# The gate third of w_ada multiplied between the sample steps, and weight casts described by rows of 1024 numbers

**Profile.** One profiled execution on the slowest core, in us unless ns is written; L12 is line 12 of the kernel. 1 busy time (PEld: TensorE's weight loads), 2 busy tenths in 40 slices (PEclk: granted clock), 3 DMA queues, 4 the chain that ended last, 5 costly groups with the idle time before them and its releaser, 6 DMA issues.

```text
span 1434.5 us, 43687 instructions; the slowest of 8 cores (1404.8 to 1434.5 us)
## 1 busy us (share of the span) xinstructions
PE 1109.7 (77%) x16232; PEld 908.1 (63%) x16232; DVE 955.4 (67%) x1904; ACT 773.3 (54%) x1583; POOL 193.8 (14%) x323
## 2 busy tenths in 40 slices
PE   6894265655635468799889989988989989988976
PEld 6893154544522347577777777767767867876865
DVE  0010144556452388889988888988888988988764
ACT  1000011212322486878778787778678777867452
POOL 0001013244310002120020111102002102001000
PEclk9996585665658689799999999999999999998978
DMA  9989823895414645156665665556665664663654
GB/s 230 196 202 161 165 69 47 124 125 104 119 31 146 203 122 186 56 168 200 202 199 183 191 206 184 192 156 207 193 185 179 207 207 131 218 220 107 194 161 170
DMA packets 134827, 234.81 MB, mean 164 GB/s; under 512 B 43002, under 2 KB 44347, under 8 KB 134060
## 3 DMA queue, kind: packets, MB, share of 16 engines
q1 hardware_dynamic: 130720, 210.68, 48.2%
q0 software_dynamic: 1152, 18.12, 10.2%
q10 hardware_dynamic: 2748, 3.21, 0.9%
HBM read 236.37 MB, written 31.85 MB: 187 GB/s over the span
## 4 chain that ended last, share of the span: by engine, by line
PE 55%; DVE 17%; issue 10%; DMA 7%; ACT 7%; SPq 2%; DVEq 1%; POOL 0%; ACTq 0%; POOLq 0%
PE pv L196 35%; PE pa L196 19%; DMA sb_stg<-wblk 3%; DVE sb_acc L188 2%; DVE sb_nd L178 2%; SPq L1610 2%; ACT sb_junk L205 1%; DMA sb_wf<-w_ada 1%; ACT L205 1%; DVE sb_gt L188 1%; DMA sb_XY<-n 1%; DMA sb_wr<-wblk 1%; PE pa L1790 1%; ACT sb_NN L205 1%; DVE sb_mg L178 1%
## 5 line engine op out<-in xcount | busy, mean ns | idle before, releaser
L196 PE MATMUL pv<-sb_hTp,sb_wr 128*128 128x256 bf16 x1584 | 202.9, 285 | 5.9 <-ACT sb_hTp L205 2.0
L196 PE MATMUL pa<-sb_hTp,sb_wr 128*128 128x256 bf16 x1552 | 193.0, 282 | 3.0 <-DMA sb_wr<-wblk 1.4
L196 PEld LDWEIGHTS pv<-sb_hTp,sb_wr 128*128 128x128 bf16 x1584 | 154.9, 102 | 38.8 <-issue 12.4
L196 PEld LDWEIGHTS pa<-sb_hTp,sb_wr 128*128 128x128 bf16 x1552 | 152.5, 101 | 31.1 <-issue 6.8
L205 ACT ACT_TABLE_LOAD x78 | 100.1, 1283 | 40.6 <-PE pa L196 12.3
L188 DVE SCALAR_TENSOR_TENSOR sb_acc<-sb_QKr,sb_pconv,sb_acc 128x256 f32<-128x256 f32 x192 | 103.9, 582 | 11.8 <-ACT sb_acc L205 1.8
L196 PE MATMUL pv<-sb_sT,sb_wf 128*128 128x17 f32 x384 | 82.4, 375 | 5.8 <-DMA sb_wf<-w_ada 5.1
L196 PEld LDWEIGHTS pv<-sb_sT,sb_wf 128*128 128x128 f32 x384 | 82.3, 333 | 6.0 <-issue 6.0
L205 ACT ACTIVATE sb_NN<-pa 128x512 bf16<-128x512 f32 (+1 forms) x102 | 53.8, 542 | 37.5 <-PE pa L196 36.6
L178 DVE TENSOR_TENSOR sb_TT<-sb_TT,pv 128x256 bf16<-128x256 bf16 x128 | 53.9, 421 | 23.4 <-DVE sb_TT L178 4.0
L196 PE MATMUL pv<-sb_wr,sb_mg 128*128 128x256 bf16 x512 | 60.1, 277 | 6.5 <-DVE sb_mg L178 6.3
(11 more groups left out here) (570 smaller groups left out, 2867.4 us busy)
## 6 DMA issues: line engine op xcount, KB each, us to landing
sb_wr<-wblk SPq DMA_DIRECT2D x272, 512.0 KB, 4.7
wblk<-wblk_in POOLq DMA_DIRECT2D x34, 512.0 KB, 13.2
sb_stg<-wblk SPq DMA_DIRECT2D x34, 512.0 KB, 8.4
sb_wf<-w_ada SPq DMA_DIRECT2D x24, 512.0 KB, 9.9
sb_xh<-xall SPq DMA_DIRECT2D x16, 512.0 KB, 6.7
sb_xp<-xall SPq DMA_DIRECT2D x16, 512.0 KB, 5.1
y<-sb_xp SPq DMA_DIRECT2D x16, 512.0 KB, 3.2
sb_HsR<-S SPq DMA_DIRECT2D x8, 256.0 KB, 17.4
```

Source lines behind the costliest of these rows:

```text
L196: return pe.matmul(out, lhsT=lhsT, rhs=rhs, start=start, stop=stop, skip_group_check=True)
```

**Old kernel.**

| | us |
|---|---|
| measured, median of three (lowest to highest) | 1428.42 (1424.63 to 1462.32) |
| the profiled execution's own time | 1435.53 |
| span of its slowest core | 1434.5 |
| TensorE busy | 1109.7 (77%) |
| VectorE busy | 955.4 (67%) |
| ScalarE busy | 773.3 (54%) |
| GpSimd busy | 193.8 (14%) |
| queue of the casts (q0): 1152 packets, 18.12 MB | 10.2% of 16 engines |

**Task.**

```python
def mixer_layer(x, c, ...):
    ada_shift, ada_scale, ada_gate = jnp.split(jax.nn.silu(c) @ w_ada + b_ada, 3, axis=-1)
    h = rmsnorm(x, g_norm) * (1.0 + ada_scale[:, None]) + ada_shift[:, None]
    p = h @ w_in
    ...                                   # RWKV-7 branch (y_a) and mLSTM branch (hb) from p
    merged = jax.nn.sigmoid(gl_a) * (out_a @ w_up_a) + jax.nn.sigmoid(gl_b) * (out_b @ w_up_b)
    x = x + ada_gate[:, None] * (merged @ w_out)
    return x, (...)                       # and all end states
```

**Patch.** The prologue multiplies 16 blocks of `w_ada` instead of 24. Each of the last eight (the gate) is loaded into the fifth ring buffer (`gs`) and multiplied (`ga`) at a place in the list of sample steps. `GTx` takes over that ring buffer's space at the end, and `gates` moves from the projection to behind the fifth RWKV step of the third head pair. The thresholds by which the casts are started are rescaled to 16 blocks. A cast's source and destination are described with the partition axis outermost, in rows of 1024 numbers. The place of `states` in the prompt's list is computed with one more bound.

```diff
-GATES = ((2, 1), (5, 2), (8, 3), (11, 4), (14, 5), (17, 6), (19, 7), (21, 8), (22, 9))
+GATES = ((1, 1), (3, 2), (5, 3), (7, 4), (9, 5), (11, 6), (12, 7), (14, 8), (15, 9))
...
-    k.GTx = k.Ho[:].rearrange("p s j -> p (s j)").rearrange("p (k t) -> p k t", t=128)
+    k.GTx = k.wf[4][:].rearrange("p (k t) -> p k t", t=128)
...
-    for blk in range(24):
+    for blk in range(16):
         pe.wait_ge(*m.at(f"wf{blk % NF}", blk))
...
-        if blk == 15:
-            pe_head(k)
+    pe_head(k)
...
+def pe_S_ga(k, n):
+    pe, m, RV = k.pe, k.m, k.RV
+    pe.wait_ge(*m.at("wf4", 16 + n))
+    pb = RV.fill(pe, "ga", n)[:, 0, 0:17]
+    ws = k.wf[4][:].rearrange("p (k n) -> p k n", n=128)
+    for kk in range(8):
+        i = mm(pe, pb, ws[:, kk, :], k.sT[:, kk, :], start=kk == 0, stop=kk == 7)
+    i.then_inc(RV.full, 1)
...
+def dve_S_ga(k, n):
+    v, V, RV = k.nc.vector, k.V, k.RV
+    pb = RV.take(v)[:, 0, 0:17]
+    ts(v, k.GT[:, n, :], pb, k.bgT[:, n:n + 1], None, ALU.add).then_inc(*V.frees(RV))
+    if n == 7:
+        v.wait_ge(*V.last)
+        cp(v, k.GTx.rearrange("p k (s t) -> p k s t", t=8), k.GT[:, :, 1:17].unsqueeze(3).to_broadcast([128, 8, 16, 8])).then_inc(*V.put("gT"))
...
-            g.dma_start(out=k.wblk[b0:b0 + n], in_=k.wblk_in[b0:b0 + n]).then_inc(*m.dma(f"cast{q}", i))
+            g.dma_start(out=k.wblk[b0:b0 + n].rearrange("b p c -> p b c"), in_=k.wblk_in[b0:b0 + n].rearrange("b p c -> p b c")).then_inc(*m.dma(f"cast{q}", i))
...
+def sp_S_ga(k, n):
+    sp, m = k.nc.sync, k.m
+    if n:
+        sp.wait_ge(*k.RV.filled("ga", n - 1))
+    sp.dma_start(out=k.wf[4][:], in_=k.w_ada[16 + n]).then_inc(*m.dma("wf4", 16 + n))
...
-    sp.wait_ge(*m.at('ada', 23))
+    sp.wait_ge(*m.at('ada', 15))
     sp_S_state(k, "S", 0)
...
-    order = [("sh",), ("vt",), ("r1", 0), ("shl",), ("gates",)]
+    order = [("sh",), ("vt",), ("r1", 0), ("shl",)]
...
-    return order + [it for _, _, it in both]
+    order += [it for _, _, it in both]
+    loads = [("g4",), ("r5", 0), ("r7", 0), ("r10", 0, 0), ("r3", 1), ("r5", 1), ("r7", 1), ("r10", 1, 0)]
+    for n, it in enumerate(loads):
+        order.insert(order.index(it) + 1, ("gs", n))
+    for n, it in enumerate(loads[1:] + [("r3", 2)]):
+        order.insert(order.index(it), ("ga", n))
+    order.insert(order.index(("r5", 2)) + 1, ("gates",))
+    return order
...
-    last = order.index(("Y", 4 * NS - 1))
+    last = max(order.index(("Y", 4 * NS - 1)), order.index(("mu", NS - 1, 1)))
```

More of the change, by code:

```diff
@@ L373, in memory_psum @@
     k.QV = Ring(nc, "prompt_dve", halves[1:])
-    k.ada = [v[1][:, 0:512], v[1][:, 512:1024], v[2][:, 0:512]]
+    k.ada = [v[1][:, 0:512], v[1][:, 512:1024]]
 def sl_(e):
@@ L477, in pe_S_sh @@
     pe_proj_fm(k, ((1, 7), (3, 9), (5, 11), (0,)), 13, "PSb")
-    pe.wait_ge(*m.at("gT"))
+    pe.wait_ge(*m.at("init"))
     pe.wait_ge(*m.at("sh0"))
@@ L1083, in dve_head @@
     tt(v, hT[:].rearrange("p k (s t) -> p k s t", t=8), hv, Bb, ALU.add).then_inc(*V.put("hT", 0))
[L1084 to L1087, removed]
 def dve_S_sh(k):
@@ L1679, in sp_samples @@
             sp_S_shl(k)
+        elif name == "gs":
+            sp_S_ga(k, *at)
         elif name == "cvs":
@@ L3021, in pe_program @@
     pe_prologue(k)
-    sample = {"gates": pe_S_gates, "sh": pe_S_sh, "vt": pe_S_vt, "shl": pe_S_shl, "r1": pe_S_r1, "r2": pe_S_r2, "r3": pe_S_r3, "r4": pe_S_r4, "r5": pe_S_r5, "r6": pe_S_r6, "r7": pe_S_r7, "r8": pe_S_r8, "r9": pe_S_r9, "r10": pe_S_r10, "r11": pe_S_r11, "r12": pe_S_r12, "tm": pe_S_tm, "qk": pe_S_qk, "cv": pe_S_cv, "cvs": pe_S_cvs, "if": pe_S_if, "g4": pe_S_g4, "m1": pe_S_m1, "m2": pe_S_m2, "m3": pe_S_m3, "m4": pe_S_m4, "m5": pe_S_m5, "m6": pe_S_m6, "m7": pe_S_m7, "m8": pe_S_m8}
+    sample = {"ga": pe_S_ga, "gates": pe_S_gates, "sh": pe_S_sh, "vt": pe_S_vt, "shl": pe_S_shl, "r1": pe_S_r1, "r2": pe_S_r2, "r3": pe_S_r3, "r4": pe_S_r4, "r5": pe_S_r5, "r6": pe_S_r6, "r7": pe_S_r7, "r8": pe_S_r8, "r9": pe_S_r9, "r10": pe_S_r10, "r11": pe_S_r11, "r12": pe_S_r12, "tm": pe_S_tm, "qk": pe_S_qk, "cv": pe_S_cv, "cvs": pe_S_cvs, "if": pe_S_if, "g4": pe_S_g4, "m1": pe_S_m1, "m2": pe_S_m2, "m3": pe_S_m3, "m4": pe_S_m4, "m5": pe_S_m5, "m6": pe_S_m6, "m7": pe_S_m7, "m8": pe_S_m8}
     for name, *at in k.sorder:
@@ L3058, in dve_program @@
     dve_head(k)
-    sample = {"gates": dve_S_gates, "sh": dve_S_sh, "shl": dve_S_shl, "rend": dve_S_rend, "r1": dve_S_r1, "r2": dve_S_r2, "r3": dve_S_r3, "r3b": dve_S_r3b, "r4": dve_S_r4, "r5": dve_S_r5, "r6": dve_S_r6, "r7": dve_S_r7, "r8": dve_S_r8, "r11": dve_S_r11, "r12": dve_S_r12, "cv": dve_S_cv, "qk": dve_S_qk, "cvs": dve_S_cvs, "tap": dve_S_tap, "cs": dve_S_cs, "if": dve_S_if, "g4": dve_S_g4, "mend": dve_S_mend, "m1": dve_S_m1, "m2": dve_S_m2, "m3": dve_S_m3, "m4": dve_S_m4, "m5": dve_S_m5, "m6": dve_S_m6, "m7": dve_S_m7, "m8": dve_S_m8}
+    sample = {"ga": dve_S_ga, "gates": dve_S_gates, "sh": dve_S_sh, "shl": dve_S_shl, "rend": dve_S_rend, "r1": dve_S_r1, "r2": dve_S_r2, "r3": dve_S_r3, "r3b": dve_S_r3b, "r4": dve_S_r4, "r5": dve_S_r5, "r6": dve_S_r6, "r7": dve_S_r7, "r8": dve_S_r8, "r11": dve_S_r11, "r12": dve_S_r12, "cv": dve_S_cv, "qk": dve_S_qk, "cvs": dve_S_cvs, "tap": dve_S_tap, "cs": dve_S_cs, "if": dve_S_if, "g4": dve_S_g4, "mend": dve_S_mend, "m1": dve_S_m1, "m2": dve_S_m2, "m3": dve_S_m3, "m4": dve_S_m4, "m5": dve_S_m5, "m6": dve_S_m6, "m7": dve_S_m7, "m8": dve_S_m8}
     for name, *at in k.sorder:
```

**After the run.** Run time went up by 1.5%.

The changed kernel took 1447.0 us (median of four runs, 1442.3 to 1457.7) against 1427.2 us for the kernel before (median of four, measured beside it). The ratio is 1.0154, with a 95% interval of 1.0117 to 1.0192, so it is slower by 1.2 to 1.9%. The profiled execution took 1442.3 us, and the span of its slowest core (core 2) is 1441.3 us.

What follows compares the result with a forecast made beforehand. The front was taken as bound by TensorE's w_ada products until about 105 us, then by DMA bytes. Shorter front -22, exposed products +14, moved transposes -3 and short rows 0 gave -11 us: 1417 us, range 1398 to 1434.

Steps and rivals of the forecast that it cites:

- a front 22 us shorter: Front: eight blocks, 4.2 MB, leave the DMA-full stretch, 25 us at mean bandwidth; 22 us taken off.
- 14 us of exposed products in the sample steps: Samples' recurrence steps: the eight moved blocks' products cost 23 us at worst; 14 us taken.
- 3 us for the moved gate transposes: Gate transposes: moving them behind a later step saves 3 us.
- loads of these blocks have DMA room at 0.64: Samples' recurrence steps: the eight blocks' loads fit beside a DMA share of 0.64; no cost counted.
- block time: Samples' recurrence steps: a block of 3.4 us at full clock takes an estimated 5.4 us at granted clock 0.64.
- the forecast's worst case: Recurrence steps: all eight blocks exposed at half clock, 6.9 us each, time 1458 us; slower by over 2%: 0.05.
- placing the products before long waits: Samples' recurrence steps: only a block before a long wait is free; two meet 10.2 us, two about 3.7 us.
- hope for a higher clock: Samples' recurrence steps: the more crowded TensorE probably gets a higher clock, part of lowering 23 us to 14 us.
- the 0 for the short rows of the casts: Casts: shorter rows leave their bytes alone and let other loads in between; counted as 0.

**Why the prediction was wrong.**

The forecast was 1417 us, by a front 22 us shorter, 14 us of exposed products in the sample steps and 3 us for the moved gate transposes. Measured were 1447.0 us for 1427.2, slower by 1.5%.

**The main cause is the wait for the gate blocks' loads, which the forecast did not have.** The eight blocks share one buffer. A load can't be issued before the product of the block before it, then goes out behind the loads of states and beside casts of weights that GpSimd starts at the same steps, and is needed a few steps later. In the changed kernel TensorE waited 27.8 us for them, averaged over the cores, from 200 us on. With the same loads and products but three buffers, each load issued two places earlier, those waits were gone and the kernel took 1419.4 us, ratio 0.9975 (0.9955 to 0.9995) instead of 1.0154: some 25 us. Of these, 21 us lie in the sample steps, where the two kernels differ; the rest is scatter of the front.

**The step that failed** is "loads of these blocks have DMA room at 0.64", by which the wait for them was put at nothing. The 0.64 is the mean of one slice of 50 us (300 to 350 us) of the kernel before; in the slice ahead of it (250 to 300 us) the share was 0.87 on that core and 0.70 to 0.87 over the eight, and both are means over bursts. In the changed kernel the longest wait on the slowest core, 13.35 us, ended a stretch from 236 to 256.5 us with the DMA engines at 0.99; up to 247 us the casts alone took 91.6% of them. On all cores that load, the second block's, took 14.8 to 22.4 us from issue to landing, at a share of 0.94 to 1.11, while the fourth block's, outside a burst, took 3.4 to 4.4 us. So there was no room just when the load went out. The forecast also never compared the time from issue to landing with the time from issue to use. The gate blocks' products stand 8 to 18 us apart on that core when their waits are taken off, and the page before gave 9.9 us as the median landing of a `w_ada` block, with five buffers to cover it. Three buffers did not make the loads quicker: issued behind the state loads, they still took 13.2 to 23.4 us, and nobody waited. Whether keeping the casts out of these steps would do the same for one buffer was not run.

**The exposed products were sized too high, and their block time was wrong.** A block was put at 5.4 us, by scaling 3.4 us, taken for the full clock, with the granted clock of 0.64. It took 3.4 to 3.6 us at a granted clock of 0.50, and 1.96 us at 1.00, so 3.4 us was already the slow price, and the 6.9 us a block of the forecast's worst case never came up. Once the loads were prefetched, the stretch from the gate step of the mLSTM branch (`g4`, which ends the front) to the up-projection took 234.8 us for 228.7 before, so products and moved transposes together cost some 6 us there, not 14. The idea of placing the products before long waits was right: with three buffers TensorE's work in that stretch grew by some 26 us, and its waits of all kinds fell from 96.9 to 77.3 us. The hope for a higher clock did not come true: its mean over that stretch was 0.62 before and in the changed kernel, 0.64 with three buffers. The waits for VectorE's `Xb` (a tile of the RWKV steps) fell from 23.8 to 11.8 us, though 7.5 us came new as waits for VectorE to take a gate block's result. That the products were not the main cause was also seen directly: with seven eighths of them left out and one buffer kept, the kernel was still slower than before (ratio 1.0086), and the waits for loads rose from 27.8 to 36.2 us.

**The front gained about half of what was forecast.** That it is bound by bytes fits the runs: casts started later let TensorE reach the head (the first products behind `w_ada`) at 72.4 us instead of 83.3 us, and the end of the front did not move beyond its scatter. The step `g4` began 11.4 us earlier than in the kernel before, at 201.1 us instead of 212.5; two more kernels with the same front had 196.4 and 198.9 us. The gain is 11 to 16 us, while 22 us and 3 us for the moved transposes had been counted; the 3 us were never measured alone. The term at fault is the 0 for the short rows of the casts (rows of 1024 numbers, 1.9 KB a packet instead of 15.7 KB). With long rows in the kernels with one and three buffers, `g4` began at 190.0 and 193.0 us, some 7 us earlier than with short rows and 21 us earlier than before. Short rows alone, on the kernel before, cost 5.9 us at that step and made it slower by 0.5% (0.16 to 0.86%). They delay the casts themselves: the slowest landed after 42.5 us instead of 31.4 us, the median of those started in the first 150 us after 17.0 us instead of 13.1, and the projection waits for just those weights.

The Trainium skill, "DMA: Bandwidth & Descriptors", section "Queues, rings and completion order", says that each DMA engine round-robins between the queue rows it has work for, a packet at a time, and that a packet is typically 9 to 17 descriptors. If what the profile counts are descriptors, a turn of the casts carries fewer bytes at 1.9 KB each than at 15.7 KB; the later landings agree, but no run here shows the turns themselves.

Whether the short rows still cost anything with three buffers stays open: two runs of long rows with three buffers gave a ratio of about 0.995, against 0.9975 with short rows. Long rows moved the front's end, but the stretch behind it took 6.5 us longer in the changed kernel (262.4 for 255.9) and 2.9 us longer with three buffers. Open is also why the three-buffer kernel, 10 us ahead of the kernel before at the up-projection, is only some 4 us faster; the profiled execution of the kernel before was itself 8 us above its median.

The path to the other side that the forecast named, all products exposed at half clock for 1458 us, came close to the time by luck: the mechanism was another.

**What to carry to other kernels.**

Work moved out of a prologue into a latency-bound stretch takes its loads with it: ask how long before its use each load can be issued, and compare that with the landing time under the traffic of that moment. A DMA share averaged over 50 us does not give it: here a mean of 0.63 from 225 to 250 us was 0.19 up to 236 us and 0.99 from there to 256.5 us. One buffer means that this lead is the distance between two uses; buffers whose own first use comes later (here the two gate tiles) are free prefetch space. And the way a transfer is cut into packets can cost time even if no byte changes: here some 7 us of a front that waited for those transfers.

**What the runs showed of the hardware that was not expected.**

The same block of sixteen float32 instructions (128x128 weights, 17 columns) took 3.57 us in a stretch with granted clock 1.00 (the 2.4 GHz level), 3.57 us at 0.50 (1.2 GHz), and 1.96 us at 1.00. Busy time by stretch in the changed kernel:

```profile
79.50:83.00 3.50, 3.50 (x17) 3.50 (x17) 0.00 (x0) 0.00 (x0) 0.68 (x1) 1.00 1.06 195
...
256.50:260.00 3.50, 3.48 (x16) 3.48 (x16) 0.00 (x0) 0.00 (x0) 0.00 (x0) 0.50 1.12 204
...
295.30:297.20 1.90, 1.90 (x21) 1.89 (x18) 1.62 (x3) 0.45 (x1) 1.43 (x3) 1.00 0.52 119
```

The timeline has the blocks at 79.47 (3.57 us), 256.52 (3.57 us) and 295.31 (1.96 us). So in the prologue the granted clock of the records does not agree with the durations, and scaling the prologue's time by the clock of another stretch was bound to fail. The Trainium skill, "TensorE: Matmul & The Clock Gate", section "Seeing it yourself", warns that the clock gate's trace events have been observed to be unreliable on trn2; the first of these rows agrees.

Issuing one load of 512 KB held SyncE's queue for 0.33 us at best and for 10.8 us behind the loads of the states and beside the casts, with the DMA engines at 0.99 from 236 to 256.5 us.
